# Twelve merge-gate tiles taken out of the input projection and computed between the steps of the two scans

**Profiler page.** The page is one execution under the profiler, slowest core; times in us unless marked ns, Lnnn a source line. Parts: engine busy times, 40 slices in busy tenths (PEclk is TensorE's granted clock), DMA queues, the critical chain, the costliest instruction groups (busy, mean ns, idle before and its releaser), DMA issues. The chain is left out here.

```text
span 1052.7 us, 14611 instructions; the slowest of 8 cores (1040.8 to 1052.7 us)
## 1 busy us (share of the span) xinstructions
PE 904.3 (86%) x5612; PEld 795.6 (76%) x5612; DVE 555.5 (53%) x951; ACT 431.6 (41%) x847; POOL 163.2 (15%) x192
## 2 busy tenths in 40 slices
PE   4599999989989999999865687786498878999996
PEld 1378999969979999788643576676498876988884
DVE  2534367663233344110034674457758569999984
ACT  4353322231136544120118042534554466565652
POOL 0300000000001311101151202000435301111110
PEclk9799999989989999999978686769699889999997
DMA  8733455454464767314155173550254335656620
GB/s 266 246 120 109 142 165 166 147 183 158 164 205 123 216 216 222 127 40 125 50 154 187 54 222 107 167 186 1 102 191 146 128 140 182 218 201 211 209 82 24
DMA packets 65782, 160.63 MB, mean 153 GB/s; under 512 B 6512, under 2 KB 31264, under 8 KB 64816
## 3 DMA queue, kind: packets, MB, share of 16 engines
q1 hardware_dynamic: 59728, 138.73, 42.0%
q0 software_dynamic: 5984, 20.96, 5.1%
HBM read 139.32 MB, written 20.35 MB: 152 GB/s over the span
## 5 line engine op out<-in xcount | busy, mean ns | idle before, releaser
L277 PE MATMUL acc<-uh,wh 128*128 128x274 f32 (+3 forms) x616 | 165.0, 322 | 2.1 <-issue 2.1
L1009 DVE TENSOR_TENSOR wl<-raw,wh 128x1024 fp32r<-128x1024 f32 x58 | 70.9, 1225 | 181.4 <-ACT wh L893 181.2
L277 PE MATMUL acc<-uh,wl 128*128 128x274 f32 (+3 forms) x616 | 162.8, 319 | 0.0
L277 PE MATMUL acc<-ul,wh 128*128 128x274 f32 (+3 forms) x616 | 162.7, 319 | 0.0
L277 PEld LDWEIGHTS acc<-uh,wh 128*128 128x128 f32 x616 | 114.9, 191 | 16.7 <-issue 16.5
L277 PEld LDWEIGHTS acc<-ul,wh 128*128 128x128 f32 x616 | 115.9, 191 | 0.0
L277 PEld LDWEIGHTS acc<-uh,wl 128*128 128x128 f32 x616 | 115.6, 191 | 0.0
L893 ACT ACTIVATE wh<-raw 128x1024 fp32r<-128x1024 f32 x58 | 61.4, 1061 | 106.0 <-DMA raw<-in_w_in_ch 98.1
L2648 PE MATMUL acc_o<-a_hi,wh_o 128*128 128x274 f32 x192 | 59.4, 309 | 13.1 <-DVE a_lo L2674 11.0
L3027 DVE SCALAR_TENSOR_TENSOR y<-gp,par,y 128x128 f32<-128x128 f32 (+1 forms) x176 | 64.9, 368 | 7.2 <-ACT gp L2939 1.7
L2844 PE MATMUL uacc<-u,wh_u 128*128 128x274 f32 x176 | 52.5, 298 | 6.1 <-DVE u L3015 5.1
(11 more groups left out here) (412 smaller groups left out, 1911.8 us busy)
## 6 DMA issues: line engine op xcount, KB each, us to landing
raw<-in_w_in_ch SPq DMA_DIRECT2D x53, 512.0 KB, 5.7
raw_u<-in_w_up SPq DMA_DIRECT2D x44, 512.0 KB, 4.5
raw<-in_w_ada SPq DMA_DIRECT2D x38, 512.0 KB, 6.1
raw<-in_w_o SPq DMA_DIRECT2D x24, 512.0 KB, 3.9
raw_d<-in_w_down SPq DMA_DIRECT2D x22, 512.0 KB, 3.7
scr_xbc<-branch POOLq DMA_DIRECT2D x10, 576.0 KB, 8.3
raw<-scr_xbc SPq DMA_DIRECT2D x9, 640.0 KB, 7.4
wa<-in_w_ada SPq DMA_DIRECT2D x10, 512.0 KB, 11.0
```

The lines of the kernel that those rows point to most:

```text
L277: ins = pe.matmul(acc[:, bank, 0:n], w, act[:, kt, t0:t0 + n], start=(kt == 0 and s), stop=(last_k and e))
L1009: dve.tensor_tensor(lo, w, hi.bitcast(F32), ALU.subtract).then_inc(lo_done, 1)
```

**Old kernel.**

| what | value |
|---|---|
| measured, median of 3 (lowest to highest) | 1051.63 us (1050.75 to 1057.47) |
| the profiled execution, its own time | 1054.45 us |
| span of its slowest core (of all cores) | 1052.7 us (1040.8 to 1052.7) |
| TensorE busy | 904.3 us (86%) |
| VectorE busy | 555.5 us (53%) |
| ScalarE busy | 431.6 us (41%) |
| GpSimd busy | 163.2 us (15%) |
| ScalarE's copy of a 128x1024 weight tile | 1061 ns |
| VectorE's subtraction for the low part | 1225 ns |
| 512 KB weight tile loaded through SyncE's queue, issue to landing | 5.7 us (median of 53) |
| 576 KB store of an output through GpSimd's queue, issue to landing | 8.3 us (median of 10) |

**Reference program.**

```python
u = rmsnorm(h, norm_mix) * (1 + scale1) + shift1
z, xbc, dt_raw, q, k, v, o, i_raw, f_raw, gates = split(u @ w_in)      # w_in: 1024 x 7744
y_ssd = (rmsnorm(ssd_scan(silu(conv(xbc)), dt_raw) * silu(z))) @ w_o_ssd
y_ml  = (rmsnorm(mlstm_scan(q, k, v, i_raw, f_raw)) * sigmoid(o)) @ w_o_ml
g_ssd, g_ml = split(gates)                                             # 2 x 1024 channels
h = h + gate1 * ((sigmoid(g_ssd) * y_ssd + sigmoid(g_ml) * y_ml) @ w_out)
h = h + gate2 * conv_ffn(rmsnorm(h, norm_ffn) * (1 + scale2) + shift2)
return rmsnorm(h, final_norm), new_states
```

**Patch.** Twelve of the 16 merge-gate tiles leave `project`. During tiles 2 to 10 and 13 to 15 their weights are each loaded through GpSimd's queue into the fourth weight slot, split there by ScalarE (high) and VectorE (low), and both parts are stored to DRAM, again through GpSimd's queue; the next raw tile is loaded when both stores have landed. Until tile 17 `project` has three weight slots in place of four. The rounded input (high and low, own columns) is stored and loaded again too. In the scans GpSimd loads the parts of one tile at a time into one of two buffers, and TensorE computes each tile in four parts of six products, placed between the scan's steps; ScalarE copies the result into the gate's buffer in SBUF, and the sigmoid is applied later. The loads of the raw mLSTM values and of the first state move from the SSD forward scan into the mLSTM states, and the masked copies of C for the first chunks from the SSD forward scan into the SSD states. All blocks end without GpSimd's drain, and the barrier after clearing semaphores is one of semaphores alone.

```diff
@@ -107,7 +107,9 @@
 
 TX, TK, TQ, TZ, TO, TG = 1, 13, 17, 21, 29, 37
 TC = TX + 10
-NT = 53
+MOVED = 12
+NT = 53 - MOVED
+KEPT = NT - TG
 
 
...
                  "gate": ctx.enter_context(nc.sbuf_tensor("gate_ml", [P, KD, M], F32)),
+                 "gate_s": ctx.enter_context(nc.sbuf_tensor("gate_ssd", [P, KD, M], F32)),
                  "raw_in": open_sems(nc, *[f"o_raw{i}" for i in range(O_RING)])}
         ahead["gate_in"], = open_sems(nc, "o_gate_ml")
         with ExitStack() as scan:
 
...
+            mix["x_in"], mix["done"], mix["used"] = open_sems(nc, "mix_x_in", "mix_done", "mix_used")
+            ml = {"kc": branch[:, 1, :, :].rearrange("p i t -> p (i t)")[:, 0:K_RING * 4 * C].rearrange(
+                      "p (r i t) -> p r i t", r=K_RING, i=4),
...
@@ -258,7 +268,7 @@
 def clear_sems(nc, first=0):
 
     nc.clear_and_free_semaphores(OPEN[first:])
-    nc.all_engine_barrier()
+    nc.all_engine_barrier(sem_only=True)
     del OPEN[first:]
 
 
...
@@ -334,7 +344,7 @@
         wa_in = open_sems(nc, *[f"wa_in{i}" for i in range(OWN_RING)])
         unit_done, line_ready, cond_zero, ones_ready, masks_in, u_act = open_sems(
             nc, "unit_done", "line_ready", "cond_zero", "ones_ready", "masks_in", "u_act")
-        block = ctx.enter_context(nc.Block())
+        block = ctx.enter_context(nc.Block(no_gpsimd_drain=True))
         UNITS = 16
 
         LINES = (0, 2, 1, 3)
...
@@ -614,6 +624,60 @@
             pool.wait_ge(lo_p, 1)
 
 
+def gate_of(mix, j):
+
+    n = KEPT + j
+    return mix["gate"][n // KD][:, n % KD, :]
+
+
+def mix_slot(mix, j):
+
+    return mix["w"][:, j % 2, :, :, :]
+
+
+def load_mix_tile(pool, scr, mix, j):
+
+    if j >= 2:
+        pool.wait_ge(mix["done"], j - 1)
+    pool.dma_start(mix_slot(mix, j), scr["gw"][j].bitcast(F32R)).then_inc(mix["w_in"][j % 2], 16)
...
+MIX_PARTS = 4
+
+
+def mix_part(pe, mix, acc, j, part):
+
+    if part == 0:
+        pe.wait_ge(mix["w_in"][j % 2], 16 * (j // 2 + 1))
+        pe.wait_ge(mix["x_in"], 32)
+        if j >= 2:
+            pe.wait_ge(mix["used"], j - 1)
+    w = mix_slot(mix, j)
+    H = KD // MIX_PARTS
+    for kt in range(part * H, (part + 1) * H):
+        for n, (p, x) in enumerate(((0, mix["h"]), (0, mix["l"]), (1, mix["h"]))):
+            m = pe.matmul(acc[:, j % 2, 0:M], w[:, p, kt, :], x[:, kt, :], start=(kt == 0 and n == 0),
+                          stop=(kt == KD - 1 and n == 2), skip_group_check=True)
+    if part == MIX_PARTS - 1:
+        m.then_inc(mix["done"], 1)
+
...
+    act.wait_ge(mix["done"], j + 1)
+    act.activation(gate_of(mix, j), acc[:, j % 2, 0:M], ACT.Copy).then_inc(mix["used"], 1)
+
+
+def split_ahead(i):
+
+    return i - 2 if 2 <= i < TC else i - TK + 9 if TK <= i < TK + MOVED - 9 else None
+
+
 def schedule():
...
@@ -734,7 +802,7 @@
 
         def weight_slot(i):
 
-            n = i % SLOTS
+            n = i % 3 if i <= TQ else (i + 1) % SLOTS
             if n > FIRST:
                 return wh4[:, :, :], wl4[:, :, :]
             return first["wh"][:, n], first["wl"][:, n]
@@ -753,8 +821,10 @@
             if i >= NT + V_PARTS:
                 eng.wait_ge(v_used, i - NT - V_PARTS + 1)
                 return
-            if i >= SLOTS:
-                eng.wait_ge(tile_done, i - SLOTS + 1)
+            if i == TQ + 1:
+                eng.wait_ge(split_out, 16 * 2 * MOVED)
+            elif i >= 3:
+                eng.wait_ge(tile_done, i - 2 if i <= TQ else i - SLOTS + 1)
 
         def out_slot(i):
             return (i - TX) % ORING, (i - TX) // ORING
...
@@ -932,6 +1001,12 @@
                 if step == "outer":
                     act.wait_ge(tok_done, i - G0)
                     act.activation(eo[:, :, :], tok[:, 0:NO + 1, :], ACT.Exp).then_inc(tok_out, 1)
+                j = split_ahead(i)
+                if j is not None:
+                    act.wait_ge(split_in, 16 * (j + 1))
+                    if j:
+                        act.wait_ge(split_out, 16 * 2 * j)
+                    act.activation(wh4[:, :, :], split_raw[:, :, :], ACT.Copy).then_inc(split_hi, 1)
                 act.wait_ge(tile_done, i + 1)
                 if i < TX:
                     for rows, dst in ((slice(0, 48), row["a"][:, :]), (slice(64, 80), row["b"][ML, :])):
...
+                if j is not None:
+                    dve.wait_ge(split_hi, j + 1)
+                    dve.tensor_tensor(wl4[:, :, :], split_raw[:, :, :], wh4[:, :, :].bitcast(F32), ALU.subtract
+                                      ).then_inc(split_lo, 1)
...
             pool.memset(pad_l[:, :, :, :], 0.0).then_inc(pad_zero, 1)
+
+            def load_split(j):
+                pool.dma_start(split_raw[:, :, :], a["w_in_ch"][NT + j]).then_inc(split_in, 16)
+
+            load_split(0)
+            for n, x in enumerate((uh, ul)):
+                pool.dma_start(scr["mix"][n], x[:, :, S0:S0 + M].bitcast(F32)).then_inc(mix_stored, 16)
             for n, i in enumerate(outs):
                 s, _ = out_slot(i)
+                j = split_ahead(i)
+                if j is not None:
+                    pool.wait_ge(split_hi, j + 1)
+                    pool.dma_start(scr["gw"][j][:, 0, :, :], wh4[:, :, :].bitcast(F32)).then_inc(split_out, 16)
+                    pool.wait_ge(split_lo, j + 1)
+                    pool.dma_start(scr["gw"][j][:, 1, :, :], wl4[:, :, :].bitcast(F32)).then_inc(split_out, 16)
+                    pool.wait_ge(split_out, 32 * (j + 1))
+                    if j + 1 < MOVED:
+                        load_split(j + 1)
                 pool.wait_ge(ob_ready, n + 1)
                 if i < TC:
                     dst, w = scr["xbc"][i - TX], T
...
@@ -1493,6 +1599,10 @@
                     decays0_exp(act, f)
                 if n > SG:
                     decays_exp(act, g, f, n - 1)
+                if n == SG + 1:
+                    for c in range(2):
+                        act.wait_ge(f["bc_in"][c], 16)
+                        masked_c(act, k, f, c)
             decays_exp(act, g, f, S_EARLY - 1)
 
...
@@ -1517,6 +1627,12 @@
 
             for s in range(OUT_RING):
                 pool.wait_ge(early["stored"][s], 16 * len(range(s, NT - TX + V_BLOCKS * NA, OUT_RING)))
+            pool.wait_ge(tr_done, NA - 1)
+            for n, y in enumerate(("h", "l")):
+                pool.dma_start(mix[y][:, :, :], scr["mix"][n].bitcast(F32R)).then_inc(mix["x_in"], 16)
+            pool.wait_ge(tr_done, NA)
+            for j in range(2):
+                load_mix_tile(pool, scr, mix, j)
 
         @block.vector
         def _(dve):
...
                 load_v_chunk(sp, scr, ml, n)
-            sp.dma_start(ml["c0"][:, :, :, :], a["s_ml"]).then_inc(ml["c0_in"], 16)
-            for n in range(NC, NC + V_RING):
-                load_v_chunk(sp, scr, ml, n)
+
+        MIX_LOADS = {0: 2, 5: 3, 11: 4}
 
         @block.gpsimd
         def _(pool):
...
@@ -1659,6 +1775,9 @@
                 if q in (1, 2) and 1 <= c < NC - 1:
                     pool.wait_ge(y_done, SG * c)
                     dt_x(pool, g, f, x, c + 1, q - 1)
+                if u in MIX_LOADS:
+                    load_mix_tile(pool, scr, mix, MIX_LOADS[u])
+            load_mix_tile(pool, scr, mix, 5)
 
         @block.tensor
...
@@ -1686,6 +1805,9 @@
                                   start=True, stop=True)
                 m.then_inc(sc_done, 1)
 
+            FILL = {2: ((0, 0),), 3: ((0, 1),), 4: ((0, 2),), 5: ((0, 3), (1, 0), (1, 1), (1, 2), (1, 3)),
+                    7: ((2, 0),), 9: ((2, 1),), 10: ((2, 2),), 11: ((2, 3),), 13: ((3, 0),), 14: ((3, 1),),
+                    15: ((3, 2),), 16: ((3, 3),)}
             scores(0)
             for u in range(STEPS):
...
@@ -1708,6 +1830,8 @@
                                                   s[:, gh * 256:gh * 256 + 256], start=True, stop=True,
                                                   skip_group_check=True)
                             m.then_inc(fb_done, 1)
+                for j, part in FILL.get(u, ()):
+                    mix_part(pe, mix, gacc, j, part)
                 if 1 <= u <= U:
                     w = u - 1
                     cw, q, v = w // SG, w % SG, w // 2
...
@@ -1749,21 +1873,17 @@
 
         @block.scalar
         def _(act):
-            def one_group(c):
-                act.wait_ge(bc_in[c % 2], 16 * (c // 2 + 1))
-                if c >= 2:
-                    act.wait_ge(sc_done, c - 1)
-                    act.wait_ge(fb_done, 2 * (c - 1))
-                for half in range(2):
-                    act.activation(cm[:, c % 2, half, :, :], bc[:, c % 2, 2:4, :], ACT.Copy,
-                                   scale=const(k, f"half{half}")).then_inc(cm_ready, 1)
-
-            one_group(0)
-            one_group(1)
             for u in range(S_EARLY, U):
                 decays_exp(act, g, f, u)
                 if u == S_EARLY:
-                    one_group(2)
+                    mix_out(act, mix, gacc, 0)
+                    act.wait_ge(bc_in[0], 32)
```

(82 more changed lines are left out.)

60 lines of the change are left out of this document (38 added, 22 removed).

**Outcome.** Change in run time: +0.48%.

Over 22 runs each the changed kernel takes 1059.92 us (median; 1055.63 to 1073.26) and the kernel before 1055.0 us (1050.75 to 1102.75). The ratio is 1.0048, with a 95% interval of 1.003 to 1.0067: slower by half a per cent, some 5 us. In some executions of either kernel the cores of one die show a lower granted clock and the time is a few per cent longer (1102.75 us is one); the ratios leave these out, the medians in us do not. The profiled execution of the changed kernel took 1057.06 us, and the spans of its cores are 1042.2 to 1055.0 us.

The account below looks back on a forecast made before the run. The prediction took TensorE alone as the limit at the gate tiles, and the store-and-load turn as the largest new term in the convolved tiles. It summed 1052 - 36 - 14 + 10 + 38 = 1050 us, range 1018 to 1080.

Parts of the forecast that it names:

- The gate tiles: Merge-gate tiles, where TensorE alone is the limit: 3.0 us a tile, so taking out twelve saves 36 us.
- Barriers and the copies of C: Stage ends: no drain and earlier copies act on exposed waits of 9.2 and 6.6 us, half counted; 14 us saved in all.
- other stage ends: Beyond the two exposed waits, barriers without a drain save a little more, within the 14 us.
- The scans: Twelve tiles need at least 36 us again: 26 us hidden in waits and a higher clock, 10 us added.
- The turns of the split: Convolved tiles: turns of about 19.5 us, 5 us above the tile, over eight turns; 38 us added, key tiles included.
- The key tiles: Key tiles of the projection: 7 us added, within the 38 us.

**Why the prediction was off: one term was left out, three were sized wrongly, and they nearly cancelled.**

The prediction was no change, 1050 us; measured was 1059.92 us against 1055.0, slower by 0.5% (interval 0.3 to 0.7%).

The main cause of the outcome: the change does take 36 us of gate tiles and 7 us of barrier away, and loses 34 us of that in the convolved tiles of the projection. The largest single cause there is two stores of the rounded input, 1096 KB each, at the head of the projection. Their rows are 1096 bytes long; they kept the DMA engines nearly full for some 14 us at 90 to 160 GB/s, ScalarE waited 25 us for a weight tile, and the first Silu started at 117.9 us in place of 102.4. With these stores alone moved to the value products the kernel took 1047.98 us, ratio 0.9922 (0.9895 to 0.9949), by the ratios 13 us less than the changed kernel, and faster than the kernel before. With them in their old place and as large, but taken as runs of 8768 bytes, the ratio was 0.9916 (0.9882 to 0.995). So without this one thing the change would have gained about 0.8%.

Step by step:

- **The gate tiles, 36 us saved (3.0 us each at TensorE's limit): right.** The stretch with the z, o and gate tiles fell from 103.0 to 66.6 us, 36.4 us.
- **Barriers and the copies of C, 14 us saved: about half.** The gap between the last value product and the next stage's first transpose fell from 9.5 to 2.7 us, 6.8 us, more than the half that was counted of it; GpSimd's drain and the barrier of semaphores alone were not tried apart. The masked copies of C made earlier gave nothing that shows: the stretch from the first transposes of the SSD states to the first scores is 45.6 us against 44.7. TensorE's wait of 6.6 us for the copies is gone, but a wait of 5.8 us at the barrier ahead of it stands in its place. The prediction counted some 6 us more at other stage ends, from no row; those between the scans did not get shorter, and all that lies behind the scans gained 1.7 us.
- **The scans, 10 us added: 13 us, and in another place.** The prediction spread the 36 us of products over waits. Ten of the twelve tiles stand in the two forward scans, 30 us of products, and cost 2.2 us there: 65.8 to 67.6 us and 51.6 to 52.0 us. They fill waits, and the granted clock, between its levels of 1.2 and 2.4 GHz, was 0.81 in place of 0.74 and 0.87 in place of 0.76. The mLSTM states with two tiles grew by 7.5 us (30.9 to 38.4): 12.2 MB moved in the 54 us around them, where 8.8 MB had moved in as long a stretch before. Without the loads of ten gate weight tiles, with all products, the stage took 34.0 us and the SSD forward scan 65.8 us, so the loads cost 4.4 of the 7.5 us and the 1.8 us of the SSD forward scan; the other 3.1 us stay open. With the keys loaded ahead of the values the stage stayed at 39.6 us.
- **The turns of the split (load a raw tile, split it, store both parts), 38 us added: the mechanism right, the size twice too large.** ScalarE does wait in each convolved tile for a load that stands behind two stores, and evacuates at once behind it. But seven such turns in a row took 17.4 us each, not 19.5, against 14.5 before the change, and the next turn, which has no split, made up 4.3 us: these eight grew from 110.2 to 126.0 us. The key tiles, counted at 7 us, added 0.2. All convolved and key tiles behind the first Silu grew by 18.7 us. GpSimd waits 4.5 to 9.7 us for the stores, where 10 us were counted from their issue on. With ScalarE's copy put behind the evacuation the seven turns took 106.3 us in place of 121.6, so the wait ahead of the evacuation does lengthen them. But by the last query store the gain was gone (215.5 us from the Silu of tile 2, in place of 215.9, and 201.2 before the change), and a reciprocal of 7.34 us now stood in the way of one turn. So what sets these 15 us in all, order, traffic or the chain of twelve loads and stores, stays open.
- **Left out: the stores of the rounded input, 15.1 us in the head.** The diff showed them and the text on the change named them, but the sum had no term for them. This is the step that failed. A look at the length of their contiguous rows, M = 274 columns of 4 bytes, beside that of a weight tile, 4096 bytes, would have called for one.

The terms as measured: -36.4 - 6.8 + 15.1 + 18.7 + 13.1 - 1.7 (output projection and FFN) = +2.0 us in the two traces, against 5 us in the timed runs. The turns of the split were forecast 19 us too dear; the head 15, the barriers 7 and the scans 3 us too cheap. The forecast was 2 us faster, and the kernel came out slower, clear of noise; that the two are still so near is luck, the cancelling of these errors, and not a sum that held.

With three edits together (input stored late, split behind the evacuation, keys ahead) the kernel took 1036.1 us, ratio 0.9837 (0.9802 to 0.9873): some 17 of the 43 us saved are then kept.

The Trainium skill, page "DMA: Bandwidth & Descriptors", section "Specifications", gives 512 bytes as the smallest transfer for full rate. This case does not bear that out for these stores from SBUF to DRAM: with pieces of 1096 bytes the engines moved 90 to 160 GB/s, and the measurement decides. Whether the length of the pieces or where they start is the reason, no run here shows. The same page of the Trainium skill, in its section "Issuing engines are not separate DMA queues", says that DMAs of all issuing engines run on the same 16 DMA engines and interleave. The trace agrees: while GpSimd's two stores were under way, SyncE's weight loads of 512 KB took 13.5 and 14.8 us, and 5.7 and 9.2 us once the stores were in large pieces.

**What to carry to other kernels.**

When work is moved by way of DRAM, price every transfer that the diff adds, by the length of its contiguous pieces as well as by its bytes, and look at what else is loading at that moment: here 2.2 MB in pieces of 1096 bytes cost 13 us at the head of a stage and nothing among the value products, where the DMA share had been 0.26 (the products take 100.9 us with and without them). Products put between the steps of a scan that waits for other engines can be nearly free (30 us of products for 2.2 us), while the loads that feed them are not, in a stage where the DMA share is already 0.78. An engine that evacuates accumulators had better not wait for a transfer ahead of the evacuation, but what that is worth depends on what else is late: 9 us up to the last query store with the input stored late, 1 us without.

**What was not expected of the hardware.**

- Pieces of 1096 bytes: the DMA engines were nearly always 90% busy or more at 90 to 160 GB/s; the same 1096 KB as runs of 8768 bytes in each partition landed in 10.9 and 14.0 us in place of 16.9 and 27.9.
- With more work in the scans the granted clock of TensorE was higher, 0.87 of full speed in place of 0.76 in the mLSTM forward scan: TensorE was 4.1 us busier there, for six tiles of 3.0 us.
- One reciprocal of 48x1152 float32 values took VectorE 7.34 us, where a tensor-tensor operation of that form takes 1.34 to 1.35 us; where it stands in VectorE's order decides when a small operation behind it comes.
